# Moving the mask additions, key sums and window sums of a mixer from GpSimd to VectorE

## The edit

The three groups of GpSimd instructions in the mixer are taken out, and VectorE does the same additions at chosen places of its list. The four mask additions of a head become one instruction with a broadcast mask. Around the pooling some of VectorE's weight splits and the low part of the second pooled product change places with the pooling's own steps.

```diff
--- before (GpSimd)
-            for h in range(HEADS):
-                pool.wait_ge(r_copied, h + 1)
...
-                for S in range(TB):
-                    at = slice(S * P, (S + 1) * P)
-                    ins = pool.tensor_tensor(r_diag[:, at], r_all[h % 2][:, at], mask[:], ALU.add)
-                ins.then_inc(r_diag_made, 1)
-                pool.wait_ge(p_made, h + 1)
...
-                pool.tensor_copy(key_sum[:, 0:P], probs[:, 0:P])
...
-            for i in range(HEADS):
...
-                for s in range(g + 1):
...
-                    pool.tensor_copy(dst[:, 0:sh], src[:, 0:sh])
-                    pool.tensor_tensor(dst[:, sh:T], src[:, sh:T], src[:, 0:T - sh], ALU.add).then_inc(win_step, 1)
...
+++ after (VectorE)
+                def diagonal(h):
+                    dve.wait_ge(r_copied, h + 1)
+                    if h >= 1:
+                        dve.wait_ge(e_made, h)
+                    dve.tensor_tensor(r_diag.rearrange("p (a n) -> p a n", n=P),
+                                      r_all[h % 2].rearrange("p (a n) -> p a n", n=P),
+                                      mask[:].unsqueeze(1).broadcast_to([P, TB, P]), ALU.add).then_inc(r_diag_made, 1)
+
...
                 qk_lo(6)
+                diagonal(0)
                 split_next()
...
+                def keys_of(h):
+                    dve.wait_ge(p_made, h + 1)
+                    if h >= 1:
+                        dve.wait_ge(num_made, h)
+                    dve.tensor_copy(key_sum[:, 0:P], probs[:, 0:P])
+                    dve.tensor_tensor(key_sum[:, P:T], probs[:, P:T], probs[:, S_OFF[1]:S_OFF[1] + 3 * P],
+                                      ALU.add).then_inc(ks_step, 1)
+                    for S in (2, 3):
+                        dve.wait_ge(ks_step, (TB - 2) * h + S - 1)
+                        add = dve.tensor_tensor(key_sum[:, S * P:T], key_sum[:, S * P:T],
+                                                probs[:, S_OFF[S]:S_OFF[S] + T - S * P], ALU.add)
+                        add.then_inc(ks_step if S == 2 else ks_made, 1)
+                def windows(i):
...
+                    g = HEADS - 1 - i
+                    src = pool_u[i % 2]
+                    dve.wait_ge(pu_made, i + 1)
+                    for s in range(g + 1):
+                        dst = pool_sums[i % 2][s % 2]
+                        sh = 1 << s
+                        if s > 0:
+                            dve.wait_ge(win_step, win)
+                        dve.tensor_copy(dst[:, 0:sh], src[:, 0:sh])
+                        dve.tensor_tensor(dst[:, sh:T], src[:, sh:T], src[:, 0:T - sh], ALU.add).then_inc(win_step, 1)
+                        win += 1
+                        src = dst
+
                 probs_of(0)
+                keys_of(0)
...
                 split_next()
+                diagonal(1)
                 split_next()
...
                     if h == 1:
+                        diagonal(2)
                         split_next()
+                    if h == 2:
+                        diagonal(3)
                     gate(h)
...
                         probs_of(h + 1)
+                        keys_of(h + 1)
...
                 pool_in(0)
                 split_next()
+                windows(0)
                 mixed(HEADS - 1)
                 mixed_lo(HEADS - 1)
                 pool_in(1)
-                split_next()
                 pool_mean(0)
                 pool_lo(0)
+                split_next()
+                windows(1)
                 pool_in(2)
-                split_next()
                 pool_mean(1)
                 pool_lo(1)
+                split_next()
                 pool_mixed_lo(0)
+                windows(2)
                 pool_mean(2)
                 pool_lo(2)
                 pool_in(3)
+                windows(3)
+                pool_mean(3)
+                pool_lo(3)
                 split_next()
                 pool_mixed_lo(1)
-                pool_mean(3)
-                pool_lo(3)
                 pool_mixed_lo(2)
                 pool_mixed_lo(3)
```

More of the change, by code:

```diff
@@ L1148, in _ @@
             pool.dma_start(arena[:, 4], pool_w).then_inc(pw_in, 16)
-            for h in range(HEADS):
-                pool.wait_ge(r_copied, h + 1)
[L1151 to L1154, removed]
-                for S in range(TB):
-                    at = slice(S * P, (S + 1) * P)
-                    ins = pool.tensor_tensor(r_diag[:, at], r_all[h % 2][:, at], mask[:], ALU.add)
-                ins.then_inc(r_diag_made, 1)
-                pool.wait_ge(p_made, h + 1)
-                if h >= 1:
-                    pool.wait_ge(num_made, h)
-                pool.tensor_copy(key_sum[:, 0:P], probs[:, 0:P])
[L1165 to L1174, removed]
-            for i in range(HEADS):
-                g = HEADS - 1 - i
-                pool.wait_ge(pu_made, i + 1)
-                src = pool_u[i % 2]
-                for s in range(g + 1):
[L1180 to L1183, removed]
-                    pool.tensor_copy(dst[:, 0:sh], src[:, 0:sh])
-                    pool.tensor_tensor(dst[:, sh:T], src[:, sh:T], src[:, 0:T - sh], ALU.add).then_inc(win_step, 1)
-                    win += 1
-                    src = dst
             pool.wait_ge(last_rinv, 1)
@@ L1668, in pool_mixed_lo @@
                                              ).then_inc(pmx_made, 1)
+                def keys_of(h):
[10 more added lines that the diff above has]
+                        add.then_inc(ks_step if S == 2 else ks_made, 1)
+                win = 0
+                def windows(i):
+                    nonlocal win
+                    g = HEADS - 1 - i
[10 more added lines that the diff above has]
+                        src = dst
                 probs_of(0)
+                keys_of(0)
                 for tb in range(TB):
```

## The program it belongs to

```python
h = rmsnorm(x, mix_norm); proj = h @ w_in        # q, k, v, o gate, i/f gates, pool channels
# heads: scores weighted by exp of a causal log-decay, normalised by the key sum
dlog = jnp.where(causal, dlog, -jnp.inf)
scores = jnp.einsum('bhcld,bhcsd->bhcls', qc, kc) * dw
qn = jnp.sum(scores, axis=-1) + ...
hm = num / den; hm = o_gate * rmsnorm(hm) * mh_norm
# pooling: trailing mean over windows of 2, 4, 8, 16 tokens, minus the token itself
for gi, win in enumerate((2, 4, 8, 16)):
    outs.append((cs - lag) / count - ug)
mixed = jnp.einsum('bsgc,gcd->bsgd', pooled, pool_w) * pool_scale
x = x + concat(hm, mixed) @ w_out
```

## Baseline

| what | value |
|---|---|
| time, median of 3 runs | 928.86 us (927.55 to 929.27) |
| the profiled execution | 928.5 us, its span 926.7 us |
| TensorE (PE) busy | 901.4 us, 97% |
| VectorE (DVE) busy | 686.3 us, 74% |
| ScalarE (ACT) busy | 454.7 us, 49% |
| GpSimd (POOL) busy | 56.4 us, 6% |
| chain that ended last | PE 45%, DVE 31%, DMA 11%, issue 8%, ACT 4% |

### Profiler output for the unedited kernel

One profiled execution on the slowest core, in us unless ns is written; L12 is line 12 of the kernel. 1 busy time (PEld: TensorE's weight loads), 2 busy tenths in 40 slices (PEclk: granted clock), 3 DMA queues, 4 the chain that ended last, 5 costly groups with the idle time before them and its releaser, 6 DMA issues.

```text
span 926.7 us, 15643 instructions
## 1 busy us (share of the span) xinstructions
PE 901.4 (97%) x5600; PEld 811.6 (88%) x5600; DVE 686.3 (74%) x1172; ACT 454.7 (49%) x749; POOL 56.4 (6%) x71
## 2 busy tenths in 40 slices
PE   8989999999999999999989999999999999999996
PEld 6879999999888888888878788999999999888885
DVE  7889999999643434678886679799999998534334
ACT  5655666666432323544772356566665665323220
POOL 5000000000000000001443300000000000000001
PEclk9999999999999999999999999999999999999998
DMA  6223333332433323222121232332333332433312
GB/s 238 67 93 105 110 104 98 106 111 70 150 112 114 106 98 114 69 91 69 69 69 46 69 114 69 93 113 91 111 107 98 102 102 90 137 114 95 110 46 91
DMA packets 38996, 91.73 MB, mean 99 GB/s; under 512 B 4288, under 2 KB 6464, under 8 KB 38960
## 3 DMA queue, kind: packets, MB, share of 16 engines
q1 hardware_dynamic: 38784, 90.79, 29.8%
q0 software_dynamic: 176, 0.46, 0.2%
HBM read 89.14 MB, written 2.10 MB: 98 GB/s over the span
## 4 chain that ended last, share of the span: by engine, by line
PE 45%; DVE 31%; DMA 11%; issue 8%; ACT 4%; DVEq 1%; SPq 0%; ACTq 0%
PE ps L350 14%; PE ps L352 14%; PE ps L351 14%; DVE w_lo L1317 11%; DMA raw<-weights 10%; DVE sums L1298 3%; DVE sums L1309 3%; DVE work L1345 3%; DVE work L1351 1%; DVE work L1353 1%; DVE work L1342 1%; DVE w_lo L1200 1%; DVE sums L1302 1%; DVE w_lo L1764 1%; PE ps L391 1%
## 5 line engine op out<-in xcount | busy, mean ns | idle before, releaser
L1200 DVE TENSOR_TENSOR w_lo<-raw,w_hi 128x1024 fp32r<-128x1024 f32 x84 | 105.3, 1255 | 125.6 <-ACT w_hi L764 119.3
L350 PE MATMUL ps<-act_hi,w_hi 128*128 128x512 f32 (+1 forms) x486 | 185.8, 382 | 1.8 <-DVE act_lo L1206 1.6
L352 PE MATMUL ps<-act_hi,w_lo 128*128 128x512 f32 (+1 forms) x486 | 184.9, 381 | 0.0
L351 PE MATMUL ps<-act_lo,w_hi 128*128 128x512 f32 (+1 forms) x486 | 184.9, 380 | 0.0
L445 PE MATMUL ps<-xg_hi,w_hi 128*128 128x256 f32 x608 | 175.2, 288 | 3.3 <-DVE work L1329 1.9
L447 PE MATMUL ps<-xg_hi,w_lo 128*128 128x256 f32 x608 | 172.1, 283 | 0.0
L446 PE MATMUL ps<-xg_lo,w_hi 128*128 128x256 f32 x608 | 171.9, 283 | 0.0
L764 ACT ACTIVATE w_hi<-raw 128x1024 fp32r<-128x1024 f32 x76 | 80.2, 1056 | 167.4 <-PE ps L352 164.0
L445 PE MATMUL ps<-xe_hi,w_hi 128*128 128x256 f32 x456 | 128.3, 281 | 4.3 <-ACT work L840 2.4
L447 PE MATMUL ps<-xe_hi,w_lo 128*128 128x256 f32 x456 | 127.2, 279 | 0.0
L446 PE MATMUL ps<-xe_lo,w_hi 128*128 128x256 f32 x456 | 127.2, 279 | 0.0
(11 more groups left out here) (194 smaller groups left out, 1404.0 us busy)
## 6 DMA issues: line engine op xcount, KB each, us to landing
raw<-weights SPq DMA_DIRECT2D x85, 512.0 KB, 3.3
raw<-weights SPq DMA_DIRECT2D x152, 256.0 KB, 2.7
first<-weights SPq DMA_DIRECT2D x8, 256.0 KB, 6.2
x<-x_t SPq DMA_DIRECT2D x8, 256.0 KB, 6.2
out<-x SPq DMA_DIRECT2D x6, 256.0 KB, 2.4
out<-x SPq DMA_DIRECT2D x4, 128.0 KB, 2.3
arena<-pool_w POOLq DMA_DIRECT2D x1, 256.0 KB, 4.0
vec<-vecs SPq DMA_DIRECT2D x1, 73.5 KB, 1.8
```

The source lines that it names most:

```text
L350: pe.matmul(acc, hi, m_hi, start=first, stop=False)
L351: pe.matmul(acc, hi, m_lo, start=False, stop=False)
L352: return pe.matmul(acc, lo, m_hi, start=False, stop=last)
L1200: dve.tensor_tensor(w_lo[:, k % SLOTS], raw[:, k % RAWS], f32(w_hi[:, k % SLOTS]), ALU.subtract).then_inc(lo_made, 1)
```

## A guess before measuring

TensorE was taken as nearly always busy in the mixer, so the change acts where it waits for VectorE's late operands. 928.9 - 0.5 (heads) + 5.3 (late product) + 1 (clock) gave about 934.7 us, range 929.8 to 938.5.

## Timing with the edit

Run time went up by 0.63%.

The changed kernel takes 933.57 us (median of 6 runs, 932.59 to 935.55) against 928.53 us (927.55 to 929.27): a ratio of 1.0063, 95% interval 1.0051 to 1.0075. It is 5.0 us slower; the forecast was 934.7 us. The profiled execution took 932.59 us, with a span of 930.8 us (926.7 before).

The account below looks back on a forecast made before the run.

Parts of the forecast that it names:

- The heads: In the mixer's heads, 8 us of sums added to VectorE and 5 us relieved, the rest in ScalarE waits: -0.5 us.
- The relief: Over the mixer, VectorE's operations run faster with GpSimd silent: about 9 us back against about 17 us added.
- The late product: In the pooling, the second pooled product's low part is done near 529 us, TensorE wants it near 525: +5.3 us.
- 24 matmuls of 0.22 us: TensorE's work after the second pooled product, before the last one's low part can start, at about 535.2 us.
- The clock: In the pooling, TensorE's wait of over 4 us may lower its granted clock: +1 us.

## Looking back

### Why the prediction was right

The main cause of the 5.0 us is one late operand. VectorE makes the low part of the second pooled product at 525.0 us instead of 522.1 us, because its list now has that step behind the fourth pooling group and a weight split, and TensorE, which needs it for the output projection at 521.85 us, stands still for 3.80 us and then works at a lower clock. With that one step moved ahead of the fourth group, and all the sums left on VectorE, the kernel took 927.4 us, a ratio of 0.9996 (0.9985 to 1.0008) to the kernel before; with only the new order and no sum moved it took 931.95 us, 1.0038 (1.0024 to 1.0052). So the order is enough to cause a wait of that kind and some 3.5 us of the loss, and undoing one step of it is enough to end the loss. The sums added to it where the order was late: the new order with the window sums on VectorE, and the heads as before, took 933.96 us, 2.0 us more than the new order alone.

Point by point:

- The heads were to come out about even, at -0.5 us: 8 us of mask additions and key sums against operations that run faster without GpSimd. The direction held. With the heads' sums alone on VectorE the kernel took 926.57 us, 0.9982 (0.9968 to 0.9995), a gain of about 1.7 us. In the trace the lead is 0.2 us at 530 us; another 0.7 us came later, where both kernels have the same instructions, so the trace credits the heads with little of the gain.
- The relief, the time that VectorE's other operations would save without GpSimd beside them, was sized at 9 us. VectorE's busy time rose by 4.8 us for 17.4 us of added work (four mask additions of 0.685 us, four key sums of 1.53, ten window steps of 0.85), so it was nearer 12.6 us. The rows below show which operations ran faster.
- The late product was the main term, at +5.3 us, and its mechanism is what happened, though its two times were both off. The product was to be done near 529 us and was done at 525.7 us. VectorE's stretch up to it lasted 17.3 us against 18 forecast, and it began at 508.4 us, not 510.4. Of these 2.0 us, 1.5 had been gained before the pooling: its first scaling waits for TensorE and starts at 498.23 us instead of 499.76, since TensorE's clock had not fallen in the heads this time. The remaining 0.5 us fits the operations that no longer ran beside GpSimd.
- TensorE was to want the product near 525 us and came to it at 521.85 us. Even the kernel before has that matmul at 523.56 us, so 1.4 us of the difference lay in the reading of its trace. The other 1.7 us are about what the clock in the heads gave (1.6 us); in the pooling a wait of 1.14 us for the first group went and one of 0.94 us for the third group came. None of these was in the sum. The two shifts, 3.3 us of the product and 3.2 us of TensorE, cancel by luck, and a wait of 3.80 us stood where one of over 4 us had been expected.
- From the product at 529 us the forecast went on to 535.2 us with 24 matmuls of 0.22 us, which make 5.3 us of these 6.2; the other 0.9 us had no name. Before the change that way took 6.4 us (523.56 to 529.92), with ScalarE's step behind the last of these matmuls.
- The clock was sized at +1 us and cost more: the 12 matmuls after the wait took 5.15 us (525.82 to 530.97) instead of 2.72 us at 0.227 us each, 2.4 us in all. Against it stands that the stretch from 484 to 490 us ran at full clock, which gave 1.6 us and was not forecast. That these two misses, 1.4 us more and 1.6 us less than forecast, cancel is luck too.
- In sum, 3.80 and 0.94 us of waiting and 2.4 us of slow matmuls, less 1.14 us of waiting and 1.6 us of slow matmuls that went, make 4.4 of the 4.7 us by which the last pooled product's low part starts later. The spans differ by 4.1 us and the medians by 5.0 us, where 5.8 us had been forecast.

Groups of VectorE's instructions from 425 to 540 us, before and then after the change: count, busy us, mean ns of one, then VectorE's idle time before them. The window holds 15 weight splits (L1200) before and 13 (L1159) after, so the means are what compares.

```profile
L1200 DVE TENSOR_TENSOR w_lo<-raw,w_hi 128x1024 fp32r<-128x1024 f32 x15 | 21.0, 1404 | 6.4 <-ACT w_hi L764 6.3
...
L1636 DVE TENSOR_TENSOR act_lo<-arena,act_hi 128x512 fp32r<-128x512 f32 x4 | 4.6, 1144 | 0.8 <-ACT act_hi L1054 0.8
```

```profile
L1159 DVE TENSOR_TENSOR w_lo<-raw,w_hi 128x1024 fp32r<-128x1024 f32 x13 | 15.9, 1222 | 3.6 <-ACT w_hi L764 3.5
...
L1604 DVE TENSOR_TENSOR act_lo<-arena,act_hi 128x512 fp32r<-128x512 f32 x4 | 2.7, 685 | 0.8 <-ACT act_hi L1054 0.8
```

Two operations of one size in the kernel before, VectorE's timeline and then GpSimd's beside it: start us, length us.

```profile
502.70 0.68 DVE L1631 TENSOR_TENSOR arena<-arena,ps 128x512 f32<-128x512 f32 x1
...
504.14 1.46 DVE L1636 TENSOR_TENSOR act_lo<-arena,act_hi 128x512 fp32r<-128x512 f32 x1 [0.77 <-ACT act_hi L1054]
```

```profile
502.79 1.03 POOL L1185 TENSOR_TENSOR work<-work 128x510 f32<-128x510 f32 x1
...
504.02 1.03 POOL L1185 TENSOR_TENSOR work<-work 128x508 f32<-128x508 f32 x1
```

The weight split (1404 to 1222 ns) and the subtraction (1144 to 685 ns) read both operands from SBUF, and some of them were held up beside GpSimd, as the subtraction at 504.14 us (1.46 us). The operation at 502.70 us reads one operand from PSUM; it ran beside an addition of GpSimd too and took 0.68 us, no longer than with GpSimd idle (0.69 us at 490.50 us). The Trainium skill's page "SBUF — State Buffer", in the section "SBUF: two separate sides", says that VectorE and GpSimd contend for a shared pair of ports as an exclusive lock, for a VectorE operation with two SBUF inputs when the GpSimd one reads SBUF. The trace agrees: of these two operations of one size, the one with two SBUF inputs took 1.46 us and the one with a PSUM input 0.68 us.

What stays open: with the pooling's sums and order changed and the heads left alone the kernel took 933.96 us, 1.0059 (1.0041 to 1.0077), about the whole loss, so the heads' gain of 0.2% does not show again in the full change. The intervals are too wide to say whether it is lost there.

### What to carry to other kernels

When work moves onto an engine that runs its list in order, look less at how many microseconds it adds than at which operand for the critical engine now stands behind it, and when that engine wants it. Here 17 us of additions cost nothing (a ratio of 0.9996) once one 0.75 us step stood ahead of a group that was not urgent. Count what the silent engine gives back as well: here about 12.6 us of VectorE's time, in operations such as the split and the subtraction, which had run beside it.

### What the runs showed of the hardware that was not expected

The granted clock of TensorE after similar waits differed. In the heads TensorE waits 1.7 to 2.0 us at about 482 us in every kernel; the stretch from 484 to 490 us then ran at 0.72 in the kernel before and in those with the heads' sums alone, with the pooling's sums and order alone and with the order alone, and at 1.00 in the changed kernel and in the one with the second pooled product moved ahead. With the heads' sums alone on VectorE the wait was 2.00 us and the clock fell; with the product moved ahead it was also 2.00 us and the clock held. What decides it was not found (there is one trace of each kernel), and it is worth 1.6 us either way, a third of the difference under study. Small operations on VectorE also suffered beside GpSimd: steps on 128x4 elements that take 0.16 us alone took up to 0.95 us.
